# Two norm vectors loaded by a broadcasting DMA instead of TensorE products, in a hybrid decoder layer

**Profiler page.** One profiled execution on the slowest core, in us unless ns is written; L12 is line 12 of the kernel. 1 busy time (PEld: TensorE's weight loads), 2 busy tenths in 40 slices (PEclk: granted clock), 3 DMA queues, 4 the chain that ended last, 5 costly groups with the idle time before them and its releaser, 6 DMA issues.

```text
span 904.9 us, 24602 instructions; the slowest of 8 cores (899.9 to 904.9 us)
## 1 busy us (share of the span) xinstructions
PE 863.8 (95%) x7056; PEld 624.9 (69%) x7136; DVE 705.5 (78%) x1399; ACT 776.0 (86%) x1562; POOL 401.6 (44%) x833
## 2 busy tenths in 40 slices
PE   4689999999999999999999999999999999999996
PEld 1366757777686777768686777867777786768773
DVE  3666777878788787978878797888878788887884
ACT  2387979989898989989898998989899898898993
POOL 3152335444353535435353634535353453534463
PEclk9889999999999999999999999999999999999999
DMA  7999974243313224242323324231432423143123
GB/s 170 184 157 178 206 135 107 71 124 72 97 42 109 72 71 124 71 118 47 92 63 79 115 72 123 58 100 40 106 89 72 124 71 89 38 99 72 36 58 136
DMA packets 92597, 87.95 MB, mean 97 GB/s; under 512 B 71473, under 2 KB 71985, under 8 KB 92465
## 3 DMA queue, kind: packets, MB, share of 16 engines
q1 hardware_dynamic: 84496, 70.86, 29.4%
q0 software_dynamic: 7824, 15.47, 11.3%
q10 hardware_dynamic: 146, 0.05, 0.0%
HBM read 67.88 MB, written 16.78 MB: 94 GB/s over the span
## 4 chain that ended last, share of the span: by engine, by line
PE 82%; ACT 5%; issue 4%; DMA 4%; DVE 3%; POOL 1%; DVEq 0%; ACTq 0%; POOLq 0%; SPq 0%; another core or an unknown queue 0%
PE pb L274 33%; PE pb L428 11%; PE pb L259 11%; PE pb L442 10%; PE pb L290 5%; PE pb L268 2%; PE pb L417 2%; DMA W<-w 2%; PE pb L403 1%; PE pb L269 1%; DMA NX<-wg 1%; PE pb L332 1%; PE pb L386 1%; PE pb L341 1%; ACT P L876 1%
## 5 line engine op out<-in xcount | busy, mean ns | idle before, releaser
L274 PE MATMUL pb<-ht,W 128*128 128x256 bf16 x3072 | 356.6, 273 | 0.0
L274 PEld LDWEIGHTS pb<-ht,W 128*128 128x128 bf16 x3072 | 297.9, 98 | 41.0
L1230 DVE SCALAR_TENSOR_TENSOR LU<-pb,PV,LU 128x256 f32<-128x256 f32 x384 | 172.1, 478 | 28.7 <-ACT LU L765 13.5
L1728 POOL TENSOR_TENSOR LM<-LM,IU 128x256 f32<-128x256 f32 x128 | 103.9, 813 | 98.1 <-ACT LM L799 63.9
L259 PE MATMUL pb<-ht,W 128*128 128x259 bf16 x1024 | 134.9, 284 | 4.4 <-DVE MGB L1405 2.5
L1720 POOL CAST UB<-LU 128x256 bf16<-128x256 f32 x128 | 53.2, 416 | 178.5 <-DVE LU L1230 178.5
L1252 DVE TENSOR_TENSOR_SCAN LM<-LA,HST,LM 128x256 f32<-128x256 f32 x128 | 97.6, 763 | 34.9 <-POOL LM L1728 34.9
L428 PE MATMUL pb<-W,sgl 128*128 128x512 bf16 x508 | 119.9, 379 | 1.9 <-POOL sgl L1737 0.5
L259 PEld LDWEIGHTS pb<-ht,W 128*128 128x128 bf16 x1024 | 101.4, 101 | 27.5 <-issue 11.1
L442 PE MATMUL pb<-W,sgx 128*128 128x512 bf16 x483 | 114.7, 379 | 3.0 <-DMA W<-w 1.4
L1737 POOL TENSOR_TENSOR sgl<-sgl,LM 128x256 bf16<-128x256 bf16 x128 | 88.2, 689 | 0.9 <-ACT sgl L808 0.9
(11 more groups left out here) (142 smaller groups left out, 1452.8 us busy)
## 6 DMA issues: line engine op xcount, KB each, us to landing
xl<-x SPq DMA_DIRECT2D x64, 512.0 KB, 4.1
out<-xl SPq DMA_DIRECT2D x31, 512.0 KB, 3.1
W<-w POOLq DMA_DIRECT2D x12, 1024.0 KB, 20.0
WKV<-wkv POOLq DMA_DIRECT2D x2, 1024.0 KB, 19.6
W2G<-w SPq DMA_DIRECT2D x2, 1024.0 KB, 14.0
MX<-mem SPq DMA_DIRECT2D x2, 512.0 KB, 12.3
WAI<-wai POOLq DMA_DIRECT2D x1, 512.0 KB, 15.9
out<-xl SPq DMA_DIRECT2D x2, 256.0 KB, 2.2
```

What stands on the lines that cost most here:

```text
L274: m = e.matmul(out=PB[b][:, off + i * T:off + (i + 1) * T], lhsT=W1[:, piece, dc, (c0 + i) * 128:(c0 + i + 1) * 128], rhs=HT[t % 2][:, dc, ...
L1230: m = e.scalar_tensor_tensor(out=LU[:, n % 4, :], in0=PB[b][:, kk:kk + T], scalar=pv(PV_CONVW + 4 * c + kk), in1=LU[:, n % 4, :], op0=ALU. ...
L1728: e.tensor_tensor(out=LM[:, np_ % NLM, n % 2, :], in0=LM[:, np_ % NLM, n % 2, :], in1=IU[:, np_ % NLA, n % 2, :], op=ALU.mult).then_inc(p_ ...
```

**Old kernel.**

| what | before |
|---|---|
| time, median of 3 runs | 906.51 us |
| time of the profiled execution | 906.44 us |
| its span (slowest core; cores 899.9 to 904.9) | 904.9 us |
| TensorE busy, share of the span | 863.8 us, 95% |
| ScalarE, VectorE, GpSimd busy | 776.0, 705.5, 401.6 us |
| TensorE busy in 0 to 100 us (sum of the stretches) | 72.9 us |
| TensorE busy in 100 to 880 us | 773.7 us |
| TensorE busy in 880 to 905 us | 17.2 us |
| moved in the first 110 us | 19.55 MB, mean 178 GB/s |
| share of the DMA engines in 100 to 880 us | 0.34 |
| granted TensorE clock, mean of the cores | 0.990 to 0.996 |

**Reference program.**

```python
h = rms_norm(x, norm_g)
proj = h @ w_in
u_lru, q_gla, k_gla, v_gla, g_lr, q_xa, gate = split(proj)
y_lru = rg_lru(causal_depthwise_conv(u_lru, conv_w, conv_b), ...)
y_gla = gla(q_gla, k_gla, v_gla, g_lr, w_g2, b_g, gla_norm_g)
mem_n = rms_norm(mem, mem_norm_g)
y_xa = memory_cross_attention(q_xa, mem_n, w_mem_kv)
y = concatenate([y_lru, y_gla, y_xa]) * silu(gate)
x = x + y @ w_out
return rms_norm(x, final_norm_g)
```

**Patch.** FGB and MGB are read from DRAM by two DMAs that repeat the row into all 128 partitions; `gb(2)` to `gb(5)` and their copies are gone, RW holds norm_g alone, and the readers of FGB and MGB wait for the loads. GpSimd asks for the first input weight piece, the constants, WAI and WGL directly after two small memsets, ahead of the other memsets and of the first statistics. SyncE loads the memory's first half and the constants before x. The lists of all engines, the loop and the last tiles among them, are in a new order with the same steps otherwise.

```diff
-            RW = ses.enter_context(nc.sbuf_tensor("RW", [1, 3 * D], F32))
+            RW = ses.enter_context(nc.sbuf_tensor("RW", [1, D], F32))
...
 # TensorE, start
             gb(0)
             gb(1)
             tr(0, 0)
-            gb(2)
-            gb(3)
             tr(0, 1)
-            gb(4)
+            u(0, 0)
+            u(0, 1)
             glr(0)
-            gb(5)
-            u(0, 1)
-            u(0, 0)
-            lo(0)
             u(0, 2)
...
 # ScalarE, start
-            e.dma_start(out=RW[:, :], in_=rows_d[:, :]).then_inc(ld_rows, 16)
+            e.dma_start(out=RW[:, :], in_=rows_d[:, 0:D]).then_inc(ld_rows, 16)
...
 # VectorE
-                    e.wait_ge(*released("gb", 3))
+                    e.wait_ge(ld_fgb, 16)
...
-                e.wait_ge(*released("gb", 5))
+                e.wait_ge(ld_mgb, 16)
...
-                e.tensor_copy(out=(NGB, FGB, MGB)[gi // 2][:, gi % 2 * 512:(gi % 2 + 1) * 512], in_=PB[b][:, :]).then_inc(free[b], 1)
+                e.tensor_copy(out=NGB[:, gi * 512:(gi + 1) * 512], in_=PB[b][:, :]).then_inc(free[b], 1)
...
+            idn()
+            wgh()
             gbc(0)
+            msq(0)
             gbc(1)
+            dcon()
             xn(0, 0)
+            sqa(1, 0)
             xn(0, 1)
...
 # GpSimd, start
             e.memset(ONF[:, :], 1.0).then_inc(p_onf, 1)
-            e.memset(NEGH[:, :], -0.5)
...
-            e.wait_ge(p_init, 1)
+            e.memset(NEGH[:, :], -0.5).then_inc(p_negh, 1)
+            e.wait_ge(p_negh, 1)
+            w1l(0)
             cstl()
+            wail()
+            wgll()
+            init()
             rs0(0)
-            wgll()
-            w1l(0)
             rs0(1)
-            wail()
-            w1l(7)
             w1l(1)
...
 # SyncE
+            def fgl():
+                e.dma_start(out=FGB[:, :], in_=rows_d[0:1, D:2 * D].partition_broadcast(128)).then_inc(ld_fgb, 16)
+
+            def mgl():
+                e.dma_start(out=MGB[:, :], in_=rows_d[0:1, 2 * D:3 * D].partition_broadcast(128)).then_inc(ld_mgb, 16)
...
+            mxl(0)
+            ldi()
+            ldwg()
             lxa(0, 0)
             lxa(0, 1)
-            ldi()
-            mxl(0)
+            mgl()
             lxa(1, 0)
+            mxl(1)
             lxa(1, 1)
-            ldwg()
-            mxl(1)
...
             lxa(3, 0)
-            trk(1)
...
             tp(1, 0)
+            fgl()
             for t in range(T0, NT - 1):
```

More of the change, by code:

```diff
@@ L513, in pe_program @@
             tr(1, 1)
-            k(0)
-            lg(0, 5)
+            lg(0, 5)
+            q(0)
+            u(1, 0)
+            u(1, 1)
+            k(0)
+            g(0, 0)
+            v(0, 0)
             lg(0, 6)
-            v(0, 0)
+            glr(1)
             mtr(0)
[L519 to L522, removed]
             v(0, 1)
             u(1, 2)
+            xq(0, 0)
+            g(1, 0)
             ktr(0)
-            xq(0, 0)
             g(1, 1)
@@ L530, in pe_program @@
             lg(0, 7)
-            att(0, 0)
             kv(0)
[L533 to L536, removed]
             mk(0)
             mk(1)
+            lg(1, 0)
+            sc(0, 0, 0)
+            att(0, 0)
             lg(1, 1)
-            mv(1)
-            sc(0, 0, 0)
             v(1, 0)
+            sc(0, 0, 1)
+            u(1, 3)
+            lo(1)
             o(0, 0)
-            u(1, 3)
-            sc(0, 0, 1)
-            g(0, 4)
+            mv(0)
@@ L547, in pe_program @@
             sc(0, 1, 0)
             ones(0, 0)
-            g(0, 6)
[L550 to L557, removed]
+            mv(1)
+            g(0, 4)
+            g(0, 5)
+            xq(1, 0)
+            sc(0, 1, 1)
+            ptr(0, 0)
+            xq(1, 1)
+            lg(1, 2)
+            k(1)
+            lg(1, 3)
+            pvm(0, 0)
+            u(1, 4)
@@ L558, in pe_program @@
+            u(1, 5)
+            att(0, 1)
+            g(0, 7)
+            q(1)
+            lg(1, 4)
+            g(0, 6)
             g(0, 2)
             g(0, 3)
[L560 to L564, removed]
+            ptr(0, 1)
+            u(1, 6)
+            lg(1, 5)
+            sc(1, 0, 0)
+            pvm(0, 1)
             o(0, 1)
+            g(1, 4)
+            u(1, 7)
             v(1, 1)
-            u(1, 6)
+            att(1, 0)
@@ L568, in pe_program @@
+            sc(1, 0, 1)
             ones(0, 1)
[L569 to L573, removed]
+            outa(0, 0, 1)
+            outa(0, 1, 0)
             outa(0, 0, 0)
-            outa(0, 0, 1)
-            lg(1, 5)
+            outa(0, 1, 1)
             outb(0, 0, 0)
             outb(0, 0, 1)
-            pvm(0, 1)
+            outb(0, 1, 0)
+            outb(0, 1, 1)
+            kv(1)
             for t in range(T0, NT - 1):
[L581 to L587, removed]
+                g(t - 1, 7)
+                g(t - 1, 6)
+                att(t - 1, 1)
+                glr(t)
+                sc(t - 1, 1, 0)
+                lg(t - 1, 6)
@@ L631, in pe_program @@
                 lg(t, 5)
+                outa(t - 1, 1, 0)
+                sc(t, 0, 0)
                 u(t, 7)
[L633 to L638, removed]
-            g(14, 5)
[L640 to L644, removed]
+                g(t, 4)
+                outb(t - 1, 1, 0)
+                sc(t, 0, 1)
+                att(t, 0)
+                outa(t - 1, 1, 1)
+                outb(t - 1, 1, 1)
+                kv(t)
+            g(14, 7)
+            g(14, 6)
+            g(14, 2)
+            lg(14, 6)
+            att(14, 1)
+            g(14, 5)
+            glr(15)
+            g(14, 3)
+            sc(14, 1, 0)
             lg(14, 7)
[L646 to L649, removed]
+            sc(14, 1, 1)
+            xq(15, 0)
             u(15, 0)
-            sc(14, 1, 0)
+            lo(15)
             u(15, 1)
-            sc(14, 1, 1)
-            lo(15)
-            xq(15, 0)
             o(14, 0)
             xq(15, 1)
-            ones(14, 0)
             u(15, 2)
             v(15, 0)
+            ones(14, 0)
             g(15, 0)
-            att(14, 1)
             g(15, 1)
@@ L665, in pe_program @@
             lg(15, 0)
+            lg(15, 1)
             o(14, 1)
-            lg(15, 1)
+            u(15, 3)
+            lg(15, 2)
+            k(15)
             v(15, 1)
-            lg(15, 2)
-            u(15, 3)
+            ones(14, 1)
+            u(15, 4)
             u(15, 5)
-            u(15, 4)
-            ones(14, 1)
             sc(15, 0, 0)
-            k(15)
             outa(14, 0, 0)
@@ L680, in pe_program @@
             u(15, 6)
-            sc(15, 0, 1)
             q(15)
@@ L684, in pe_program @@
             outa(14, 0, 1)
-            outb(14, 0, 1)
-            att(15, 0)
             u(15, 7)
             pvm(14, 1)
+            sc(15, 0, 1)
+            outb(14, 0, 1)
+            kv(15)
             g(15, 7)
             outa(14, 1, 0)
-            sc(15, 1, 0)
[L692 to L696, removed]
+            outb(14, 1, 0)
+            lg(15, 6)
+            outa(14, 1, 1)
+            att(15, 0)
+            lg(15, 7)
+            sc(15, 1, 0)
+            sc(15, 1, 1)
+            att(15, 1)
+            outb(14, 1, 1)
+            g(15, 2)
+            g(15, 4)
             g(15, 5)
-            sc(15, 1, 1)
-            outb(14, 1, 1)
+            o(15, 0)
             g(15, 3)
-            g(15, 2)
-            att(15, 1)
+            ones(15, 0)
             pvm(15, 0)
+            o(15, 1)
             g(15, 6)
[L705 to L709, removed]
+            outa(15, 0, 0)
             outa(15, 0, 1)
-            outa(15, 0, 0)
-            pvm(15, 1)
             ones(15, 1)
@@ L915, in act_program @@
             em(0, 1)
             tap0(0, 6)
-            ex(0, 0)
+            el(0, 0)
+            tap0(0, 7)
+            lnx(0)
             hte(1, 0)
             el(0, 1)
-            tap0(0, 7)
+            ex(0, 0)
             ex(0, 1)
-            silu(0, 0)
             th(0, 4)
             silu(0, 1)
+            tap0(1, 0)
             th(0, 5)
+            tap0(1, 1)
+            th(0, 6)
+            silu(0, 0)
+            glrc(1)
             ea(0, 2)
-            th(0, 6)
+            em(0, 2)
@@ L945, in act_program @@
-            em(0, 3)
-            enx(1)
             th(1, 1)
             mke(1)
+            pe_(0, 0, 0)
+            pe_(0, 0, 1)
+            gsq(0, 0)
+            tap0(1, 3)
+            em(0, 3)
+            gln(0, 0)
             ea(1, 0)
+            gex(0, 0)
+            enx(1)
             el(0, 3)
             lnx(1)
-            em(1, 0)
+            silu(0, 4)
+            silu(0, 5)
             ex(0, 3)
-            tap0(1, 3)
-            pe_(0, 0, 0)
-            gsq(0, 0)
@@ L957, in act_program @@
[L957 to L965, removed]
+            xc(1, 1)
+            xc(1, 0)
             th(1, 2)
             pe_(0, 1, 0)
-            xc(1, 0)
```

(362 more changed lines are left out.)

400 lines of the change are left out of this document (155 added, 245 removed).

**Forecast.** It took TensorE as never standing still long from 100 us, so sought the difference in the first 100 us: 906.5 - 9 (earlier start) + 4 (DMA, longer weight waits) = 901.5 us, between 895 and 908.

**After the run.** The kernel now needs 0.84% more time.

The changed kernel takes 913.75 us (median of 4 runs, 913.41 to 915.76) against 906.23 us for the kernel before (4 runs): ratio 1.0084, 95% interval 1.0065 to 1.0102, 7.5 us slower by the medians and 7.6 us by the ratio. It was forecast 5 us faster.

What follows compares the result with a forecast made beforehand.

Steps and rivals of the forecast that it cites:

- an earlier start: First 100 us: first projection 8 us earlier plus 1 us for a bank wait, together 9 us off.
- A longer wait for weights: Output weights, already 1.4 us late, would be waited for longer as DMA engines are full to about 110 us: 4 us on.
- The first projection at 18 us: Start: transposes in succession and the first weight piece requested at the start bring it from 26.11 us, 8 us earlier.
- the four broadcasting products: Start: four of six fp32 products, ahead of or beside the first projection, keep TensorE busy 7.9 us together.
- A wait of 5.12 us: At 40 us: a bank held by the late copy into MGB costs this wait; 1 us credited for removing it.
- The two loads of vectors: First 110 us: two broadcasts of 0.5 MB each, at 178 GB/s, an estimated 3 us each on the DMA engines.
- The strongest way to the other side: Start: DMA sets the pace, broadcasts delay later weights about 6 us, x crowded out: 911 us; slower by over 0.3%: 0.14.
- The new order of the loop: Loop and end of the kernel: new order taken as neutral, with 2 us of uncertainty either way.

**Why the prediction was wrong.**

The main cause of the slower kernel is one request in GpSimd's list. The changed kernel asks for the gates' second 1 MB weight piece only after a multiplication of tile 0's gates, at 97.35 us instead of 75.57 us. The piece lands 18.6 us after its request. On the slowest core TensorE stands 6.5 us for it, and then works at a mean granted clock of 0.70 for about 8 us, which costs 2.8 us more. With that one request moved back ahead (to 71.9 us) and all else as changed, the kernel took 904.61 us against 904.90 us for the kernel before on the same chip; left late, it took 913.75 us against 906.23 us. A pair on one chip that differs by this request alone (both with one VectorE step moved) took 905.17 and 914.18 us. So the late request costs 7.9 us (by the ratios of the first two) to 9.0 us (by the pair). The same request made late in the kernel before, with no broadcast in it, turned 904.62 us into 923.81 us.

The forecast was 901.5 us: 9 us off for an earlier start, 4 us on for longer waits for weights, and nothing for the new order of the rest. Both of its terms failed. All of the change without the late request measured 0.3 us less than before, within the noise, where 9 us had been credited; and the wait for a weight cost 7.9 to 9.0 us and not 4, by another mechanism. Point by point:

- **A longer wait for weights, 4 us, from full DMA engines.** This step failed in its mechanism. It took the DMA engines as full up to 110 us, as they are in the kernel before (share 1.04 from 80 to 100 us), and expected the output weights to be late behind them. In the changed kernel they are 0.60 busy in that stretch, with the needed piece, a weight of the gates, not asked for. The forecast didn't follow where the requests behind the first piece had moved to in GpSimd's list, and priced the new order at nothing (2 us either way) as one of the loop and the end alone. But the written-out first tiles were reordered too, and a list holds the requests for loads between arithmetic that waits: a request moved behind a waiting step is as late as that step. Bandwidth has a part only behind the request: once asked for, the piece shares DMA engines that are full (1.02 to 1.05). The rule "Overlap DMA with compute" of the Trainium skill (DMA: Bandwidth & Descriptors, Rules for kernel authors) says to issue the DMA early and to wait late. The runs agree: with the request at 71.9 us instead of 97.35 us the whole loss was gone.
- **The first projection at 18 us in place of 26.11 us, worth 8 us.** This step failed twice, in when the projection comes and in what that is worth. It came at 27.49 us. VectorE's new list has a step that waits for x of tile 1 ahead of the normalisation that TensorE needs: TensorE waited 9.0 us for it. The Trainium skill (TensorE: Matmul & The Clock Gate, Architectural detail) calls VectorE's and ScalarE's queues strict FIFO; the trace agrees, the normalisation starts at 24.11 us, right behind the step that waited for x. With that step moved back (and the weight piece asked for early) the first projection came at 21.66 us instead of 28.27 us, but the kernel took 905.17 us, the same as 904.61 us without: TensorE stood 5.08 us for the next weight, the 64 KB WGL. So coming 6.6 us earlier was worth nothing in this order of loads.
- **Removing the four broadcasting products gives 7.9 us of TensorE's time.** They are gone, and the time isn't. With the two vectors loaded by DMA alone, in the old order (the final norm's vector asked for in time), the kernel took 905.83 us against 904.62 us, ratio 1.0008 with an interval that holds 1. TensorE there waits 9.6 to 11.7 us, depending on the core, for input weights at the start, where no such wait showed before, and the first projection comes at 23.7 to 27.8 us against 24.5 to 26.3 us. That fits products that had filled time in which TensorE would have waited for weights anyway. But the 0.5 MB of the memory's vector is loaded in the same stretch: how much of these waits is owed to it was not measured apart.
- **A wait of 5.12 us behind the late copy of the memory's vector, credited with 1 us.** With the vectors loaded by DMA in the old order that wait is gone too, and TensorE waits 4.73 us for an input weight a little later, before 43.65 us.
- **The two loads of vectors at 3 us each, in the stretch of the weights.** Only the memory's vector is loaded there. The final norm's is asked for at 149.77 us in the changed kernel, behind that stretch, and lands 4.4 us later.
- **The strongest way to the other side, 911 us by loads that delay every weight and crowd out x.** The time came out near, the mechanism wasn't it. Its parts can be seen: VectorE waits 7.59 us for x at the start, and WGL takes 26.6 us from request to landing instead of 4.5 us. But all of that is also in the kernel with the one request early, which is level with before.
- **The new order of the loop as neutral, 2 us either way.** This held for the part that was measured. From the step `glr` of tile 2 to that of tile 14, twelve passes, TensorE takes a median over the cores of 625.9 us before and 627.4 us after (all eight cores 625.8 to 626.0 and 627.2 to 628.0), so the new loop order costs 1.5 us. It is in the kernel with the request early as well (627.6 us), which still ends level with before, so about as much was gained outside these passes; where, was not taken apart. The two ends on core 7 of the changed kernel:

```profile
149.21 0.40 PE L322 MATMUL pb<-ht,WGL 128*32 128x256 bf16 x8
...
777.18 0.40 PE L322 MATMUL pb<-ht,WGL 128*32 128x256 bf16 x8
```

**What to carry to other kernels.**

In a list that an engine works through in order, a DMA request is work like any other: look at what it stands behind, and at when it went out in the trace, before asking whether the bandwidth suffices. The DMA share to look at is that of the time ahead of the request, not that of the wait: here it was 0.60 from 80 to 100 us, with the request at 97.35 us, and 1.05 in the wait itself. Room left ahead of a request whose data is then waited for says that the request could have gone out earlier; full engines there leave the question open. When a start is paced by loads, taking work off TensorE there can turn into waiting, so the gain is to be counted only up to the landing of the next load that it needs.

**What the runs showed of the hardware.**

A 1 MB request that went out at 97.35 us instead of 71.9 us, with all else the same, cost 7.9 to 9.0 us. On the slowest core the wait itself was 6.5 us, and 2.8 us are in the 32 matmuls behind it, which took 6.46 us where 32 others took 3.66 us. The request for the same piece 27 us later in the kernel before cost 19.2 us, with a wait of 17.3 us. The piece and its size are the same in both; what differs is how soon behind the request TensorE needs it (3.4 us against 12.2 us).

ScalarE was 42 us busier after the change (818.4 against 776.0 us) with the same activations. The groups of its table loads (`ACT_TABLE_LOAD`) add up to 132 against 105, at 1283 ns each, so 27 more and 34.6 us; the costliest group after:

```profile
L804 ACT ACT_TABLE_LOAD x48 | 61.6, 1283 | 1.4 <-PE pb L274 0.6
```

That goes with the new order of its steps: with the broadcasts in the old order ScalarE is 776.5 us busy, with 1562 instructions as before. With the weight request early the kernel has the same ScalarE load as the changed one (819.1 us) and is level with before. So 42 us more on an engine that is then 90% busy, where TensorE is 95% busy, did not show in the kernel's time; the twelve loop passes grew by 1.5 us in all, whatever part of that is ScalarE's.
